# 24 modulation steps formed on VectorE and summed on TensorE, residuals and norms by halves, and expert weights through a ring of seven slabs

**Trace summary.** How to read it: one execution, slowest core, us unless ns; L and a number is a source line. 1 busy time by engine, 2 the same in 40 slices (tenths; PEclk the granted TensorE clock), 3 DMA queues, 4 the chain that set the end, 5 groups by cost and what they waited for, 6 DMA issues and landing times.

```text
span 3683.8 us, 39949 instructions
## 1 busy us (share of the span) xinstructions
PE 3419.7 (93%) x17124; PEld 1977.8 (54%) x17124; DVE 980.3 (27%) x2372; ACT 631.8 (17%) x1449; POOL 173.2 (5%) x197
## 2 busy tenths in 40 slices
PE   7997889999999999788999989998889999999996
PEld 3544656744444445564444444563466666666674
DVE  1334652101010011482100012468322212121212
ACT  2113632101010021362000021251100000000001
POOL 1100000000000010000000010032100000000000
PEclk9998999999999999899999999999889999999998
DMA  8421004653333221111121121201079999999996
GB/s 324 175 92 46 1 1 163 248 227 138 137 141 137 80 103 69 58 36 46 69 90 70 69 82 47 86 1 49 32 321 427 421 423 421 427 424 412 424 416 266
DMA packets 49664, 662.82 MB, mean 180 GB/s; under 512 B 6063, under 2 KB 6602, under 8 KB 9616
## 3 DMA queue, kind: packets, MB, share of 16 engines
q1 hardware_dynamic: 46960, 653.14, 43.3%
q0 software_dynamic: 2528, 7.13, 0.7%
HBM read 658.14 MB, written 2.10 MB: 179 GB/s over the span
## 4 chain that ended last, share of the span: by engine, by line
PE 80%; DVE 8%; DMA 5%; ACT 4%; issue 2%; POOL 1%; SPq 0%; DVEq 0%; POOLq 0%; ACTq 0%
PE psum L129 76%; PE psum L132 4%; ACT region L135 2%; DMA slab<-in_w_up 2%; DVE stats L151 2%; DVE region L138 1%; DMA hT<-in_w_up 1%; ACT junk L135 1%; ACT y L135 1%; POOL stats L138 1%; DMA slab<-in_w_mod 1%; DVE region L148 1%; DVE y L148 1%; DMA slab<-in_w_down 1%; DVE psum L138 1%
## 5 line engine op out<-in xcount | busy, mean ns | idle before, releaser
L129 PE MATMUL psum<-slab,region 128*64 128x256 f32 (+1 forms) x5024 | 996.9, 437 | 23.5 <-DMA slab<-in_w_up 9.1
L129 PEld LDWEIGHTS psum<-slab,region 128*64 128x64 f32 (+1 forms) x5024 | 518.2, 151 | 474.8 <-issue 332.0
L129 PE MATMUL psum<-hT,slab 128*128 128x512 f32 (+1 forms) x1956 | 747.8, 543 | 8.4 <-DVE hT L138 8.0
L129 PE MATMUL psum<-slab,hT 128*128 128x512 f32 (+2 forms) x1472 | 567.3, 542 | 1.3 <-DVE hT L145 1.3
L129 PEld LDWEIGHTS psum<-hT,slab 128*128 128x128 f32 x1956 | 372.5, 192 | 363.3 <-issue 337.6
L135 ACT ACTIVATE region<-psum 128x512 f32<-128x512 f32 (+2 forms) x440 | 175.4, 424 | 1746.2 <-PE psum L129 1330.0
L129 PE MATMUL psum<-region 128*64 128x256 f32 (+7 forms) x2628 | 376.5, 396 | 78.2 <-ACT region L135 69.5
L129 PEld LDWEIGHTS psum<-slab,hT 128*128 128x128 f32 x1472 | 272.1, 195 | 268.6 <-issue 263.7
L129 PEld LDWEIGHTS psum<-region 128*64 128x64 f32 (+3 forms) x2628 | 253.5, 167 | 177.9 <-ACT region L135 78.3
L138 DVE TENSOR_TENSOR region<-region 128x512 f32<-128x512 f32 (+7 forms) x187 | 91.2, 507 | 500.0 <-ACT region L135 498.3
L132 PE MATMUL psum<-ident,region 128*128 128x128 f32 x1176 | 187.1, 292 | 25.5 <-DVE region L148 10.4
(11 more groups left out here) (205 smaller groups left out, 1664.9 us busy)
## 6 DMA issues: line engine op xcount, KB each, us to landing
slab<-in_w_gate SPq DMA_DIRECT2D x39, 2048.0 KB, 15.5
slab<-in_w_up SPq DMA_DIRECT2D x38, 2048.0 KB, 15.8
slab<-in_w_down SPq DMA_DIRECT2D x38, 2048.0 KB, 19.8
slab<-in_w_mod SPq DMA_DIRECT2D x24, 2048.0 KB, 8.1
slab<-in_w_mlp_in SPq DMA_DIRECT2D x24, 2048.0 KB, 9.5
slab<-in_w_mlp_out SPq DMA_DIRECT2D x24, 2048.0 KB, 10.0
slab<-in_w_in SPq DMA_DIRECT2D x21, 2048.0 KB, 8.5
region<-in_w_gate SPq DMA_DIRECT2D x13, 2048.0 KB, 15.4
```

What stands on the lines that cost most here:

```text
L129: return self.real.matmul(out, lhsT, rhs, start=start, stop=stop) if self.real else Dry()
```

**Old kernel.**

| what | value |
|---|---|
| time, median of 3 runs | 3683.85 us (3683.41 to 3690.18) |
| profiled execution, its own time | 3685.8 us |
| its span | 3683.8 us |
| TensorE busy | 3419.7 us (93%) |
| VectorE busy | 980.3 us (27%) |
| ScalarE busy | 631.8 us (17%) |
| bytes moved by DMA | 662.82 MB, mean 180 GB/s |
| TensorE idle before transposes, until ScalarE's or VectorE's writes of `y` (L135, L144, L138) | 20.2 us in 3 waits, 12.3 us in 2, 8.7 us in 2 |
| the load queue waiting for `x` of the second block's residual, once | 65.6 us |

**Task.**

```python
# modulation: three times a vector through a 1024 x 6144 matrix (layer 0, layer 1, second block)
mod_x = (s_x @ w_mod[l] + b_mod[l])[:, None, :]      # s_x = silu(c)
mod_c = s_c @ w_mod[l] + b_mod[l]                    # s_c = silu(c_ctx)
...
# residual and feed-forward of the first block
x = x + g1_x * rms_norm(m_x, norm_g[l, 1])
f_x = squared_relu_mlp(modulate(rms_norm(x, norm_g[l, 2]), sh2_x, sc2_x), w_mlp_in[l], w_mlp_out[l])
x = x + g2_x * rms_norm(f_x, norm_g[l, 3])
...
# second block
mod = (c @ w_ada[l] + b_ada[l])[:, None, :]
x = x + gt1 * mixed
hf = rms_norm_2(x, g_ffn[l]) * (1 + sc2) + sh2
x = x + gt2 * expert_choice_moe(hf, w_router[l], w_gate[l], w_up[l], w_down[l])
return rms_norm_2(x, g_final)

def expert_choice_moe(xn, w_router, w_gate, w_up, w_down):   # 16 experts, 64 tokens each, hidden 2048
    aff = jax.nn.softmax((xn @ w_router).astype(jnp.float32), axis=-1)
    g, idx = lax.top_k(jnp.swapaxes(aff, 1, 2), cap)
    xs = xn[bidx, idx]
    hid = jax.nn.silu(jnp.einsum('becd,edf->becf', xs, w_gate)) * jnp.einsum('becd,edf->becf', xs, w_up)
    y = jnp.einsum('becf,efd->becd', hid, w_down) * g[..., None].astype(xn.dtype)
    return jnp.zeros_like(xn).at[bidx, idx].add(y)
```

**Patch.** Twenty-four of the modulation steps (all of layer 1 and of the second block) no longer go through TensorE's 32-column matmuls. VectorE multiplies each 128 x 512 chunk of the slab by its element of the vector and accumulates (8 instructions for each vector, 16 for layer 1, whose slabs serve two vectors), and TensorE sums over the partitions with four matmuls for each vector against a column of ones. The steps of layer 1 go one to a slab of `L0c`, those of the second block two to a slab of `L0x`. The residuals square, gate and add by halves of the row, straight from PSUM. The ring has four buffers, and seven in the experts; tokens are gathered for two experts at once, as rows, and then turned; the expert's output is multiplied by the gate as it leaves PSUM and is added to `x` directly; the last pair is scattered in two parts. Some buffers of the Hyena stage move, and one wait there changes.

```diff
-N_SLABS = 3
+N_SLABS = 4
...
         self.slab_ring.append(self.region[:, REGION - DC * SLAB_N:])
         self.slab_ring.append(self.hT[:, :, :].rearrange("p c n -> p (c n)"))
+        self.slab_ring.append(self.region[:, REGION - 2 * DC * SLAB_N:REGION - DC * SLAB_N])
+        self.slab_ring.append(self.tile("router", [P, DC * N_EXP]))
...
+SIDE_STEPS = {**{s: [(1, s)] for s in range(7)}, **{s: [(1, s - 1)] for s in range(8, 12)}, 16: [(1, 11)],
+              **{17 + s: [(2, 2 * s), (2, 2 * s + 1)] for s in range(6)}}
+SIDE_AT = {"L0c": 0, "L0x": 16}
+
+
+def side_steps(tag, slab):
+    return SIDE_STEPS.get(SIDE_AT[tag] + slab, []) if tag in SIDE_AT else []
+
+
+def side_columns(tag, slab):
+    return SIDE_STEPS.get(SIDE_AT[tag] + slab - 1, []) if tag in SIDE_AT else []
+
+
+def side_sums(k, m, n, v):
+
+    return k.y[:, 3, 0:SLAB_N] if (v if m < 2 else n % 2) else k.mod_sums[:, :]
+
+
+def sp_side(sp, k, tag, slab):
+    for m, n in side_steps(tag, slab):
+        sp_mod_step(sp, k, m, n)
+
+
+def dve_side(dve, k, tag, slab):
+    for m, n in side_columns(tag, slab):
+        dve_mod_columns(dve, k, m, n)
+    for m, n in side_steps(tag, slab):
+        _, _, first, vectors = MODULATIONS[m]
+        weights = k.slab(("mod", m, n))
+        dve.wait_ge(*k.ev("slab", ("mod", m, n)))
+        dve.wait_ge(*k.ev("vectors"))
+        for kc in range(DC):
+            dve.wait_ge(*dve.stepped())
+            for v in range(vectors):
+                sums, c = side_sums(k, m, n, v), k.vecs[:, kc, first + v:first + v + 1]
+                if kc == 0:
+                    made = dve.tensor_scalar(sums, weights[:, kc, :], c, None, ALU.mult)
+                else:
+                    made = dve.scalar_tensor_tensor(sums, weights[:, kc, :], c, sums, ALU.mult, ALU.add)
+                made.then_inc(*(dve.done("mod_sums", m, n) if kc == DC - 1 and v == vectors - 1 else dve.step()))
+        k.ev.same(("slab_read", ("mod", m, n)), "mod_sums", m, n)
+
+
+def pe_side(pe, k, tag, slab):
+
+    for m, n in side_columns(tag, slab):
+        vectors = MODULATIONS[m][3]
+        bank = pe_bank(pe, k, ("modT", m, n))
+        pe.wait_ge(*k.ev("mod_sums", m, n))
+        view = bank[:, 0:4 * vectors].rearrange("p (c s) -> p c s", s=vectors)
+        for v in range(vectors):
+            for j in range(4):
+                mm = pe.matmul(view[:, j, v:v + 1], side_sums(k, m, n, v)[:, j * P:(j + 1) * P], k.pick[:, 3:4], True, True)
+        mm.then_inc(*pe.done("mod_columns", m, n))
...
-def copy_product(e, k, stage, r, t, m):
-    e.wait_ge(*k.ev("gemm", (stage, r, t)))
-    copy(e, m[:, t, r * 512:(r + 1) * 512], k.bank((stage, r, t))).then_inc(*e.done("product", stage, r, t))
-    k.ev.same(("freed", (stage, r, t)), "product", stage, r, t)
-
-
-def act_residual(act, k, stage, tiles, m, first_waits, then, after_first=none):
+def half(h):
+    return slice(h * 512, (h + 1) * 512)
+
+
+def act_half_square(act, k, key, t, h, row, event):
+
+    act.wait_ge(*event)
+    act.wait_ge(*act.last("half_square"))
+    act.activation(k.junk[:, half(h)], row, ACT.Square, scale=D ** -0.5,
+                   accum_out=k.cols(("halves", (key, t)), 2)[:, h:h + 1]).then_inc(*act.done("half_square", key, t, h))
+
+
+def dve_half_means(dve, k, key, t):
+    halves = k.cols(("halves", (key, t)), 2)
+    for h in range(2):
+        dve.wait_ge(*k.ev("half_square", key, t, h))
+    dve.tensor_scalar(k.cols(("rms", (key, t)), 1), halves[:, 0:1], halves[:, 1:2], EPS, ALU.add, ALU.add).then_inc(
+        *dve.done("mean", (key, t)))
+
+
+def act_normed_halves(act, k, key, src, dst, t, added):
+    for h in range(2):
+        act_half_square(act, k, key, t, h, src[:, t, half(h)], k.ev(*added(t, h)))
+    act.wait_ge(*k.ev("inv_rms", (key, t)))
+    act.activation(dst[:, t, half(1)], src[:, t, half(1)], ACT.Copy, scale=k.cols(("rms", (key, t)), 1)).then_inc(
+        *act.done("normed_half", key, t, 1))
+
+
+def dve_normed_halves(dve, k, key, src, dst, t, added):
+    dve_half_means(dve, k, key, t)
+    dve.wait_ge(*k.ev("inv_rms", (key, t)))
+    dve.wait_ge(*k.ev(*added(t, 0)))
+    dve.tensor_scalar(dst[:, t, half(0)], src[:, t, half(0)], k.cols(("rms", (key, t)), 1), None, ALU.mult).then_inc(
+        *dve.done("normed_half", key, t, 0))
+
+
+
+
+
+def act_residual(act, k, stage, tiles, then, after_first=none):
     for r in range(2):
         if r == 1:
             after_first()
         for t in range(tiles):
-            if r == 0 and t % 2:
-                for event in first_waits:
-                    act.wait_ge(*event)
-            if (t + r) % 2:
-                copy_product(act, k, stage, r, t, m)
+            act_half_square(act, k, stage, t, r, k.bank((stage, r, t)), k.ev("gemm", (stage, r, t)))
             if r == 1:
-                act_mean_square(act, k, (stage, t), m[:, t, :], [k.ev("product", stage, i, t) for i in range(2)])
                 then(t)
 
 
-def dve_residual(dve, k, stage, gate, tiles, m, x, first_waits, then, after_first=none):
+def dve_residual(dve, k, stage, gate, tiles, m, x, then, after_first=none):
     for r in range(2):
         if r == 1:
             after_first()
         for t in range(tiles):
-            if r == 0 and t % 2 == 0:
-                for event in first_waits:
-                    dve.wait_ge(*event)
-            if (t + r) % 2 == 0:
-                copy_product(dve, k, stage, r, t, m)
             if r == 1:
-                dve_mean(dve, k, (stage, t))
-                for g in range(2):
-                    dve.wait_ge(*k.ev("row", gate, g))
-                    dve.wait_ge(*k.ev("product", stage, g, t))
+                dve_half_means(dve, k, stage, t)
+            dve.wait_ge(*k.ev("half_square", stage, t, r))
+            dve.wait_ge(*k.ev("row", gate, r))
+            dve.tensor_tensor(m[:, t, half(r)], k.bank((stage, r, t)), k.gate_row[:, half(r)], ALU.mult).then_inc(
+                *dve.done("gated", stage, r, t))
+            k.ev.same(("freed", (stage, r, t)), "gated", stage, r, t)
+            if r == 1:
+                dve.wait_ge(*k.ev("gated", stage, r, t))
                 dve.wait_ge(*k.ev("inv_rms", (stage, t)))
-                dve.scalar_tensor_tensor(m[:, t, :], m[:, t, :], k.cols(("rms", (stage, t)), 1), k.gate_row[:, :],
-                                         ALU.mult, ALU.mult).then_inc(*dve.done("gated", stage, t))
-                if t % 2:
-                    dve.wait_ge(*k.ev("gated", stage, t))
-                    dve.tensor_tensor(x[:, t, :], x[:, t, :], m[:, t, :], ALU.add).then_inc(*dve.done("added", stage, t))
+                for h in range(2):
+                    dve.scalar_tensor_tensor(x[:, t, half(h)], m[:, t, half(h)], k.cols(("rms", (stage, t)), 1),
+                                             x[:, t, half(h)], ALU.mult, ALU.add).then_inc(*dve.done("added", stage, t, h))
                 then(t)
 
 
-def pool_residual(pool, k, stage, tiles, m, x, then):
+def pool_residual(pool, k, stage, tiles, then):
     for t in range(tiles):
         pool_inv_rms(pool, k, (stage, t))
-        if t % 2 == 0:
-            pool.wait_ge(*k.ev("gated", stage, t))
-            pool.tensor_tensor(x[:, t, :], x[:, t, :], m[:, t, :], ALU.add).then_inc(*pool.done("added", stage, t))
         then(t)
+
+
+def added_to(stage):
+    return lambda t, h: ("added", stage, t, h)
...
+GROUPS = [(0,)] + [(e, e + 1) for e in range(1, N_EXP - 1, 2)] + [(N_EXP - 1,)]
+GROUP_OF = {e: (g, i) for g, group in enumerate(GROUPS) for i, e in enumerate(group)}
...
-    sp_token_weights(sp, k, "router", ("w_router_2", 0), D, [(0, N_EXP)])
-    k.ev.same(("slab_read", "region"), "added", "second_out", 1, TT_X - 1)
+
+    k.ev.same(("slab_read", "region_end"), "yi", 1, 1)
+    k.ev.same(("slab_read", "region"), "gemm", ("second_out", 1, TT_X - 1))
     k.ev.same(("slab_read", "hT"), "gemm", ("router", 0, TT_X - 1))
-    k.holder[N_SLABS], k.holder[N_SLABS + 1] = "region", "hT"
-    k.slab_turn = [N_SLABS] + k.slab_turn[0:2] + [N_SLABS + 1] + k.slab_turn[2:]
+    end, tokens, middle = range(N_SLABS, N_SLABS + 3)
+    k.holder.update({end: "region_end", middle: "region", tokens: "hT"})
+    first, second, third, fourth = k.slab_turn
+    k.slab_turn = [first, end, second, third, fourth, middle, tokens]
...
-def pe_gather(pe, k, ex, e):
-    i = e % 2
-    bank = pe_bank(pe, k, ("gather", e))
-    pe.wait_ge(*k.ev("chosen", e))
-    for dc in range(DC):
+        made = dve.tensor_scalar(ex.wgt[:, i, t * P:(t + 1) * P], ex.iota, rank[:, t:t + 1], ex.aff[:, t, e:e + 1],
+                                 ALU.is_equal, ALU.mult)
+    made.then_inc(*dve.done("weighed", e))
+
+
+def pe_gather(pe, k, ex, g):
+
+    n = CAP * len(GROUPS[g])
+    for e in GROUPS[g]:
+        pe.wait_ge(*k.ev("chosen", e))
+    for half in range(2):
+        bank = pe_bank(pe, k, ("rows", g, half))
         for t in range(TT_X):
-            mm = pe.matmul(bank[:, dc * CAP:(dc + 1) * CAP], k.y[:, t, dc * P:(dc + 1) * P],
```

(178 more changed lines are left out.)

310 lines of the change are left out of this document (148 added, 162 removed).

**Estimate beforehand.** Bound by TensorE in the layer-0 feed-forwards and by a full DMA (424 GB/s) in the experts; four terms sum to 78 us, less a few microseconds kept back: 3608 us, between 3584 and 3636 us.

**Outcome.** New time over old: 0.9702, so faster.

The changed kernel takes 3576.34 us (median of 4 runs, 3574.4 to 3579.76) against 3685.39 us (median of 4, 3683.41 to 3690.18) on the same chip: ratio 0.9702, 95% interval 0.9687 to 0.9717. It is 109 us faster; the forecast was 3608 us, 77 us faster, with a range that ended at 3584 us.

What follows compares the result with a forecast made beforehand.

Steps and rivals of the forecast that it cites:

- modulation: Layer-0 feed-forwards: 24 steps at 1.9 us give back 46 us, layer 1's extra column matmuls cost 12 us; net 34 us.
- the start of the experts: Start of the expert stage: with seven buffers about four more slabs are there when the experts start, 20 us.
- the tail: From the last slab to the end, 37.5 us: gate and first half done ahead, about 21 us remain, 16 us less.
- the residuals: About 41 us of TensorE's idle time hang on the residuals, of which the prediction takes 8 us.
- slower case: Layer-0 feed-forwards: VectorE holds slabs too long, twelve double steps stall TensorE 8 us each; about 3700 us, slower chance 0.03.

**Why the prediction was wrong: right in direction, short by 32 of 109 us.**

The prediction added four terms: modulation 34 us, the start of the experts 20 us, the tail 16 us, and the residuals 8 us, with a few microseconds kept back; it forecast 3608 us, and the kernel took 3576.3 us, 109 us faster than before.

**The step that failed: the residuals, taken at 8 us and worth some 37 us.** The prediction saw 41 us of idle TensorE time before transposes and took 8 us of it, without a working; what stood behind it, as its author wrote before the run that tests it, was that halves only shorten the chain behind the last tile. That is the smaller part. After each product the residual and the norm of a tile ran as one serial chain over ScalarE, GpSimd and VectorE that took 8.8 us (17.7 us for two tiles in the chain of waits), while TensorE made a tile in 6.87 us. The lateness grew from tile to tile: 14.1 us of waiting behind layer 1's feed-forward, 14.1 us behind its output product. By halves the chain takes 5.7 us, below TensorE's 6.87 us, nothing adds up, and one wait of 5.2 us is left. An estimate from these numbers divides the 8.9 us gained at each of these two ends: three tiles' lateness, 3 x (8.8 - 6.87) = 5.8 us, which the prediction left out, and 8.8 - 5.7 = 3.1 us for the shorter chain of the last tile, which at three ends is 9 us, near the 8 us it had. With residuals and norms put back to whole rows alone, the kernel took 3613.4 us, 37 us more, and its waits were those of before to 0.1 us. Two smaller runs bear out that the pace is what counts. With only the even tiles' adds moved from GpSimd (2.35 us) to VectorE (1.24 us) in the old kernel, the waits behind the last tile fell by 2.2 to 2.3 us at each stage end, although the last tile's chain had not changed; the kernel took 0.15% less (interval 0.06 to 0.23%), though most of that lay in stages that the edit does not touch. With only the norms back to whole rows in the new one, where the chain takes 6.3 us and stays below the pace, the wait grew by 0.9 us at each of two stage ends; the kernel took 5 us more, mostly before the router. That the halves, rather than the copy out of PSUM that is gone or the adds taken off GpSimd, bring the chain below the pace is not shown: the run that put whole rows back put all three back. How the 37 us divide between the stage ends that the traces show clearly (9 us at the layer-1 projection, 8 us behind the output product, 9 us behind the feed-forward, 2 us before the router) and the first 590 us is settled only in part: 2.8 us there recur in every trace, and several more differ between executions.

A second sign was there and was not used: an 8.7 us wait of TensorE early in layer 1's projection, ended by a write of GpSimd. That piece of the projection does not need the residual. But the copies of it out of PSUM are ScalarE's, and in the trace ScalarE made them at 1342.7 us, straight after norming the last tile of the late residual; GpSimd's copy waited for them. The wait is gone in the new kernel (7.1 us from the first matmul to the next piece instead of 16.2), it stayed away with the modulation back on TensorE, and came back at 8.71 us with whole rows.

**Modulation: right, a little small.** It was taken at 34 us. The layer-0 feed-forwards fell from 738.1 to 698.4 us, 39.6 us for 24 steps, and with the steps put back on TensorE alone the kernel took 3616.3 us, 39.9 us more. The slab period of the context feed-forward fell by 1.2 us (16.76 to 15.60) and that of the tokens by 2.0 us for each step (two periods of 30.41 us against one of 29.26 us with two steps and one 27.5 us without any). The prediction took 1.9 us for each step and charged 1.04 us to each of layer 1 for a second set of column matmuls. That set costs less, because consecutive groups overlap: the two groups of a layer-1 step start 0.81 us apart, so that the doubling costs 12 times 0.8 us, not 12 us.

**VectorE as the danger: rightly set aside.** The prediction's slower case was that VectorE would hold the modulation slabs too long. A fused multiply and add of 128 x 512 took 0.75 us, more than the 0.65 us derived from a 1024-wide one, but a step of layer 1, its 16 instructions overlapping slightly, still lasted 11.0 us, at the edge of the forecast 10 to 11 us; with the feed-forward's squares and the addition of the bias VectorE was busy about 12.6 us of a period of 15.6 us. TensorE waited 0.2 us in the whole of both feed-forwards. The Trainium skill, "VectorE: DVE Perf Modes", section "Mode 2×_2P", says that a float32 operation with one tensor operand in SBUF can run at twice the rate of one with two. The trace agrees: the first product of each vector, which has one, took 0.48 us, and the fused ones, which have two, 0.75 us; going from 512 to 1024 elements added 0.27 us to the one kind (0.49 to 0.75 us in the norms) and 0.53 us to the other (0.75 to 1.28 us).

**Start of the experts: the size about right, by luck.** It was taken at 20 us, for about four more slabs that lie ready when the experts start. From the first expert matmul to the last landing but one, time fell by 17 us (934 us before, 917 us after), but only two more slabs were there, seven instead of five, worth 2 x 2.1 MB at 427 GB/s, 9.8 us (an estimate). The rest goes with the rate: between 2800 and 3540 us the traffic was 422 GB/s before and 427 after, 1.2% of some 930 us, about 11 us, less a few that are lost at the end, where the last 10 us of loads ran at about half the rate. With five buffers instead of seven the kernel took 9.8 us more, and its traffic fell from a steady 427 to 424 GB/s. With the old gather and seven buffers the stage lost only 1.4 us, though TensorE was busy 588 us of the 600 us from 2900 to 3500 us, instead of 560; the kernel took 7.1 us more, 3 us of it before the first expert. So the depth of the ring buys two things, a head start and a DMA that never runs dry; the prediction named the first, took it for twice its size, and left the second out. The Trainium skill, "HBM Reference", section "Specifications (TRN2)", says that a core that streams alone measures about 425 GB/s, bounded by its 16 DMA engines; the trace agrees at 427 GB/s. By that rule a cheaper gather changes next to nothing once the ring keeps the DMA full, which is what the 1.4 us show.

**Tail: right, by the traces alone.** It was taken at 16 us. The loads stop within 3550 to 3552 us, and the span ends at 3575.0 us, 23 to 25 us later, against 37.5 us before: 12.5 to 14.5 us. No run undid this part. The gate is already in the experts' outputs, and half of the last pair is scattered before the matmuls of the last slab.

**The main cause of the outcome**, then, is that the change takes three separate losses off TensorE at once: 40 us of modulation matmuls (39.9 us when they alone were put back), 34 us at the joints between stages (37.0 us when residuals and norms alone were put back) and 35 us from the choice of the experts to the end; by the traces they add up to the 109 us measured. The miss is the second, 8 us against 34 to 37; modulation came out 6 us above its forecast, and the experts with their tail, forecast at 36 us, at 35.

**What to carry to other kernels.**

Where a serial chain on other engines follows each tile of a product, compare its length with the time in which TensorE makes a tile before you price it: above that pace every microsecond costs once for each tile, below it once for each stage. A shorter wait can give back less than its length: here 2.3 us less of waiting gave back 0.5 to 2.1 us, with TensorE at its lower clock (granted 0.50) behind the waits. Small idle pieces before the last transposes, two in a row or growing, are the mark of a chain above the pace, and a wait in the next, independent stage can belong to it as well.

A ring of buffers in front of a full DMA is deep enough when its traffic is flat; beside it, a consumer busy 28 us more in 600 cost 1.4 us in the whole expert stage. To price the head start, count the slabs that have landed when the stage begins, before and after, in the load queue's own times.

**What the runs showed of the hardware that was not expected.**

Two fused operations of VectorE on 512 elements took 1.41 us together where one on 1024 elements took 1.28 us, so halving a float32 row costs only about 0.13 us of VectorE time. With five buffers issued ahead, the DMA engines showed a busy share of 1.00 and yet moved 424 GB/s between 2800 and 3540 us, with seven 427 GB/s: a share that reads full can hide one per cent.

In every kernel with seven buffers the last loads ran at about half the rate: in the changed kernel the share falls to 0.50 at 3542 us and the last bytes land at 3551.5 us, while with five buffers the share stays near 1 until 3 us before the last bytes. Why is open; TensorE waited 1.2 us there, so it costs little.
